# Order of VectorE's score copies and of ScalarE's query exponential in a gated-linear-attention block on one Trainium2 core

## The chip, the cores and the metric

One Trainium2 chip, and one of its cores. The metric is the device time of one execution of the whole program in microseconds (us). Engines are named as in the profile: PE (TensorE, matrix products; PEld is its weight load), DVE (VectorE), ACT (ScalarE), POOL (GpSimd), SP (SyncE, which here only issues DMAs).

## The reference, cut to what matters

The program is one layer of a hybrid decoder on 592 token columns (16 meta tokens, 512 prompt tokens, 8 sequences of 8 new tokens): an RG-LRU branch and a gated linear attention (GLA) branch run on the same normalised input, are merged by gates, and a PEER expert mixer follows. The change touches the GLA branch alone:

```python
def step(S, inp):                       # one chunk of tokens, per head
    qc, kc, vc, gc = inp
    b = jnp.cumsum(gc, axis=1)
    o = jnp.einsum('bthk,bhkv->bthv', qc * jnp.exp(b), S)
    decay = jnp.exp(jnp.where(causal, b[:, :, None] - b[:, None], -jnp.inf))
    A = jnp.einsum('btshk,bshk->bths', qc[:, :, None] * decay, kc)
    o = o + jnp.einsum('bths,bshv->bthv', A, vc)
    bl = b[:, -1]
    S = jnp.exp(bl)[..., None] * S + jnp.einsum('bshk,bshv->bhkv', kc * jnp.exp(bl[:, None] - b), vc)
    return S, o
```

The scores A of 4 heads are needed for pairs of tokens with a decay between them, the queries times exp(b), and the keys times exp(bl - b).

## The kernel before, in words

Everything runs in one block with one hand-written program per engine, and semaphores between them; each engine works strictly in the order in which its lines stand. The tokens are cut into 5 chunks (four of 128 columns, the last of 80), and data lies with channels on the 128 partitions.

**Weight tiles.** The large products come in tiles: `tile(n)` (its matmuls are line 527) multiplies one 1024 x 128 block of weights with all tokens in 48 matmuls, into one of two pairs of PSUM banks. Weights arrive by DMA in `w_raw`, and POOL splits each into a high and a low part (`w_hi`, line 451, `w_lo`, line 454). POOL splits the weights of tile n as soon as tile n - 2 is done on PE. Tiles 24 to 31 (`N_ZA` and up) give gates that ACT passes through a sigmoid and sends to DRAM (`to_dram`, line 920 and 922); tiles 32 and up (`N_R` and up) do the same with a silu.

**Scores by level.** The scores within a chunk are built in 8 levels. Level 0 is the diagonal. For level lv = 1 to 7 a chunk is cut into blocks of twice `HALF[lv - 1]` = 64, 32, 16, 8, 4, 2, 1 tokens, and queries of the second half of a block meet keys of its first half. For each level, in turn:
- DVE `diffs(lv)` (lines 1296 and 1297) writes differences of `cum`, the running sum of log decays, into `zed[lv % 2]`;
- ACT `level_exp(lv)` (line 906) takes the exponential in place;
- DVE `mults(lv)` (lines 1306 and 1307) multiplies keys and queries into it and signals `zed_done`;
- PE runs `tile(N_ZA + lv)`, then one score product per chunk (line 633), each into one of four PSUM banks (4 to 7). Such a product is called a turn. Levels 0 to 7 have 5, 4, 4, 4, 5, 5, 5 and 5 turns, numbered through from 0 to 36. So level 4 has turns 17 to 21, level 5 has 22 to 26, level 6 has 27 to 31, level 7 has 32 to 36;
- DVE `keep(lv)` (line 1317, a predicated copy under the level's mask) moves each turn from its bank into `attn` and adds one to `a_copied`.

Because there are four banks, PE waits ahead of turn t until `a_copied` is at least t - 3:

```python
                    if turn >= 4:
                        pe.wait_ge(a_copied, turn - 3)
```

DVE runs `keep(lv - 2)`, `diffs(lv)`, `mults(lv)` in the loop over lv = 3 to 7. `diffs(lv)` overwrites the buffer of level lv - 2, so it waits until the products of that level are done.

**Behind the levels.** DVE copies chunk ends into `end_cum` (lines 1338 to 1340), runs `keep(7)`, and writes the keys' differences bl - b into `zed[1]` (line 1345, which completes `zed_done` 8). ACT takes the exponential of `cum` into `zed[0]` (line 932, for the queries) and of `zed[1]` in place (line 933, for the keys). DVE multiplies them into `qk` (lines 1351 and 1353). PE meanwhile runs tiles 32 and 33 (`R_FIRST` = 2) and then waits for both multiplications, because it transposes the keys next (line 647). The chunk loop follows: per chunk a silu tile, the output products (lines 660, 663), and the state products (line 671) which DVE folds into the state (line 1406).

Of the kernel before, what the change touches and what calls it, by code (L numbers as in the profile page):

```python
# [28 lines left out]
ACT = mybir.ActivationFunctionType  # L29
# [45 lines left out]
def level_span(lv):  # L75

    hs = HALF[lv - 1]
    return (CT - 1) * P if hs > DEC else TP if hs == DEC else T


def level_tiles(lv):

    last = LAST if lv == 0 else level_span(lv) - (CT - 1) * P
    return [(c, P) for c in range(CT - 1)] + ([(CT - 1, last)] if last else [])


def turns_to(lv):

    return sum(len(level_tiles(v)) for v in range(lv + 1))


TURNS = turns_to(len(HALF))
# [12 lines left out]
def build(nc, xT, trunk, up, down, cols, masks, ident, reset, segmask, iota, wgl, wg, gates, keys, conv0, h0,  # L105
          gla0, a_dram, g_dram, s_dram, yT, conv_out, h_out, gla_p, gla_s):
    def sem(name):
        return nc.semaphore(name).__enter__()
# [12 lines left out]
    def at(name, shape, dt, off):  # L121
        return nc.alloc_sbuf_tensor_at(name, shape, dt, offset=base + off)
# [33 lines left out]
    zed = [at(f"zed{i}", [P, HEADS, T], F32, r5 + i * TB // 2) for i in range(2)]  # L156
# [7 lines left out]
    cum = at("cum", [P, HEADS, T], F32, g7 + 10240)  # L164
# [142 lines left out]
    def c_(name, k=0):  # L307
# [25 lines left out]
    diff_done, exp_done, zed_done, a_done, a_copied = (  # L333
        sem(n) for n in ("diff_done", "exp_done", "zed_done", "a_done", "a_copied"))
    end_done, qe_exp, qe_done, kT_done, k_nat_done, o_done, o_copied, u_done, s_done, kseg_done, si_done = (
        sem(n) for n in ("end_done", "qe_exp", "qe_done", "kT_done", "k_nat_done", "o_done", "o_copied", "u_done",
                         "s_done", "kseg_done", "si_done"))
# [25 lines left out]
    with blk as b:  # L363
# [459 lines left out]
        def _(act):  # L823
            A = nc.scalar.activation
# [102 lines left out]
                if 3 <= m + 2 <= 7:  # L927
                    level_exp(m + 2)

            act.wait_ge(a_done, TURNS)  # L930
            act.wait_ge(zed_done, 8)
            A(zed[0][:, :, :], cum[:, :, :], ACT.Exp).then_inc(qe_exp, 1)
            A(zed[1][:, :, :], zed[1][:, :, :], ACT.Exp).then_inc(qe_exp, 1)
            A(end_cum[:, :, 0:CT + NSEQ], end_cum[:, :, 0:CT + NSEQ], ACT.Exp).then_inc(end_done, 1)
            def state_in(s):
# [17 lines left out]
            for c in range(CT):  # L953
                w = P if c < CT - 1 else LAST
# [227 lines left out]
        def _(dve):  # L1182
# [87 lines left out]
            for c in range(CT):  # L1270
                w = P if c < CT - 1 else LAST
# [4 lines left out]
            def level_views(buf, heads, lv):  # L1276

                hs = HALF[lv - 1]
                span = level_span(lv)
                out = []  # L1280
                if span == T:
                    v = buf[:, heads, :].rearrange("p h (n b) -> p (h n) b", b=2 * hs)
                    return [(v[:, :, 0:hs], v[:, :, hs:], v[:, :, hs - 1:hs])]
                for h in range(heads.start, heads.stop):
                    v = buf[:, h, 0:span].rearrange("p (n b) -> p n b", b=2 * hs)
                    out.append((v[:, :, 0:hs], v[:, :, hs:], v[:, :, hs - 1:hs]))
                return out
# [3 lines left out]
            def diffs(lv):  # L1291
                hs = HALF[lv - 1]
                z = zed[lv % 2]
                for (z0, z1, _), (c0, c1, cm) in zip(level_views(z, all_h, lv), level_views(cum, all_h, lv)):
                    n = c0.shape[1]
                    V.tensor_tensor(z0, cm.to_broadcast([P, n, hs]), c0, ALU.subtract)
                    last = V.tensor_tensor(z1, c1, cm.to_broadcast([P, n, hs]), ALU.subtract)
                last.then_inc(diff_done, 1)

            def mults(lv):  # L1300
                dve.wait_ge(exp_done, lv)
                z = zed[lv % 2]
                for (z0, z1, _), (_, q1, _), (k0, _, _) in zip(
                        level_views(z, all_h, lv), level_views(qk, all_h, lv),
                        level_views(qk, slice(HEADS, 2 * HEADS), lv)):
                    V.tensor_tensor(z0, z0, k0, ALU.mult)  # L1306
                    last = V.tensor_tensor(z1, z1, q1, ALU.mult)
                last.then_inc(zed_done, 1)

            turn = [0]  # L1310

            def keep(lv):

                for c, w in level_tiles(lv):
                    dve.wait_ge(a_done, turn[0] + 1)
                    bank = ps[0:w, 4 + turn[0] % 4, :].rearrange("p (h t) -> p h t", h=HEADS)[:, :, 0:w]
                    V.copy_predicated(attn[0:w, c, :, 0:w],  # L1317
                                      lmask[0:w, lv, 0:w].unsqueeze(1).to_broadcast([w, HEADS, w]), bank
                                      ).then_inc(a_copied, 1)
                    turn[0] += 1  # L1320
# [6 lines left out]
            mults(1)  # L1327
            mults(2)
            keep(0)
            for lv in range(3, 8):  # L1330
                keep(lv - 2)
                dve.wait_ge(a_done, turns_to(lv - 2))
                diffs(lv)
                mults(lv)
            keep(6)

            for h in range(HEADS):
                V.tensor_copy(end_cum[:, h, 0:CT - 1], cum[:, h, 0:(CT - 1) * P].rearrange("p (c t) -> p c t", t=P)[:, :, P - 1])
# [604 lines left out]
```

## Time and profile before

| what | value |
|---|---|
| median of 3 runs | 2262.32 us (2260.19 to 2263.39) |
| the profiled execution | 2258.74 us, of which the span from first to last instruction is 2256.9 us |
| TensorE's mean granted clock | 0.994 of full speed |
| PE busy | 2207.0 us (98%) |
| DVE, ACT, POOL busy | 1483.2 us (66%), 652.2 us (29%), 1233.4 us (55%) |

Busy shares are over the whole span. The stretch that the change touches lies between 200 and 300 us from the span's start; it is read from the waits, the chain of waits (the work that ended last, followed back) and the timelines of that stretch.

### The profile page before, as it was taken

How to read it: one execution, taken by the hardware profiler on the slowest of the kernel's cores; microseconds unless marked ns; L12 is line 12 of the kernel's file. 1: busy time of each engine (PE TensorE's matmuls, PEld its weight loads, DVE VectorE, ACT ScalarE, POOL GpSimd, SP SyncE). 2: the span in 40 equal slices, each digit the busy share in tenths (PEclk: the TensorE clock that was granted, in tenths of full speed). 3: DMA queues.
4: the chain of work that ended last, by engine and by line, in shares of the span. 5: the costliest groups of instructions: out<-in, count | busy, mean ns of one | idle time of the engine just before them, and what ended most of it. 6: DMA issues, size and time to landing. Idle time of an engine off the chain costs nothing.

```text
span 2256.9 us, 39556 instructions
## 1 busy us (share of the span) xinstructions
PE 2207.0 (98%) x14900; PEld 2146.9 (95%) x14900; DVE 1483.2 (66%) x3518; ACT 652.2 (29%) x818; POOL 1233.4 (55%) x929
## 2 busy tenths in 40 slices
PE   7999999999999999999999999999999999999997
PEld 7999989999999999999999999999999999999996
DVE  6432743687765486878788878321378777777776
ACT  3212322673110011223222232322333333333322
POOL 4544333354555455677777777771136565656551
PEclk9999999999999999999999999999999999999998
DMA  6445354657998757764444443444698889898963
GB/s 207 135 145 154 120 159 148 200 165 262 319 328 277 224 162 216 214 202 132 132 131 132 129 128 128 129 128 148 246 337 314 328 316 336 295 347 301 341 231 119
DMA packets 294963, 477.71 MB, mean 212 GB/s; under 512 B 33008, under 2 KB 206192, under 8 KB 292560
## 3 DMA queue, kind: packets, MB, share of 16 engines
q1 hardware_dynamic: 203008, 285.84, 40.0%
q10 hardware_dynamic: 54992, 123.20, 14.7%
q0 software_dynamic: 36864, 67.45, 8.9%
q8 instruction: 50, 0.82, 0.2%
q14 instruction: 49, 0.40, 0.1%
HBM read 394.75 MB, written 148.75 MB: 241 GB/s over the span
## 4 chain that ended last, share of the span: by engine, by line
PE 91%; DVE 6%; DMA 1%; ACT 1%; issue 1%; ACTq 0%; DVEq 0%; POOL 0%; POOLq 0%
PE ps L527 59%; PE ps L789 27%; PE ps L633 1%; PE ps L745 1%; DMA sr<-sig_scratch 1%; PE ps L687 1%; PE ps L709 1%; DVE h_lo L1210 1%; DVE rstd L1512 0%; PE ps L699 0%; PE ps L566 0%; PE ps L660 0%; DVE attn L1317 0%; DVE o L1520 0%; DVE zed L1306 0%
## 5 line engine op out<-in xcount | busy, mean ns | idle before, releaser
L1599 DVE TENSOR_TENSOR w_lo<-w_raw,w_hi 128x1024 fp32r<-128x1024 f32 x242 | 296.6, 1226 | 394.7 <-ACT w_hi L1077 392.9
L472 POOL DMA_INDIRECT gate_table<-g_sum,g_idx x384 | 416.2, 1084 | 149.4 <-issue 126.6
L1077 ACT ACTIVATE w_hi<-w_raw 128x1024 fp32r<-128x1024 f32 x242 | 256.6, 1060 | 816.5 <-PE ps L527 522.5
L527 PE MATMUL ps<-n_hi,w_hi 128*128 128x288 f32 x2048 | 439.0, 295 | 0.3 <-POOL w_lo L454 0.3
L527 PE MATMUL ps<-n_lo,w_hi 128*128 128x288 f32 x2048 | 435.7, 294 | 0.0
L527 PE MATMUL ps<-n_hi,w_lo 128*128 128x288 f32 x2048 | 434.9, 293 | 0.0
L451 POOL TENSOR_SCALAR w_hi<-w_raw 128x1024 fp32r<-128x1024 f32 x110 | 130.1, 1183 | 462.1 <-issue 346.0
L789 PE MATMUL ps<-c_hi,w_hi 128*128 128x448 f32 x1024 | 371.9, 363 | 1.0 <-issue 0.8
L789 PE MATMUL ps<-c_hi,w_lo 128*128 128x448 f32 x1024 | 371.2, 362 | 0.0
L789 PE MATMUL ps<-c_lo,w_hi 128*128 128x448 f32 x1024 | 368.8, 360 | 0.0
L527 PEld LDWEIGHTS ps<-n_lo,w_hi 128*128 128x128 f32 x2048 | 329.6, 187 | 0.0
L479 POOL DMA_INDIRECT v_buf<-value_rows,v_idx x128 | 166.1, 1298 | 297.8 <-DVE v_sum L1808 182.4
L527 PEld LDWEIGHTS ps<-n_hi,w_hi 128*128 128x128 f32 x2048 | 327.0, 188 | 0.7 <-POOL w_lo L454 0.6
L527 PEld LDWEIGHTS ps<-n_hi,w_lo 128*128 128x128 f32 x2048 | 327.2, 188 | 0.0
L454 POOL TENSOR_TENSOR w_lo<-w_raw,w_hi 128x1024 fp32r<-128x1024 f32 x110 | 287.9, 2617 | 9.2
L527 PE MATMUL ps<-h_hi,w_hi 128*128 128x288 f32 (+1 forms) x1024 | 225.5, 301 | 4.2 <-DVE st_p L1406 2.6
L527 PE MATMUL ps<-h_lo,w_hi 128*128 128x288 f32 (+1 forms) x1024 | 221.2, 297 | 0.0
L527 PE MATMUL ps<-h_hi,w_lo 128*128 128x288 f32 (+1 forms) x1024 | 220.0, 296 | 0.0
L789 PEld LDWEIGHTS ps<-c_hi,w_lo 128*128 128x128 f32 x1024 | 192.2, 188 | 14.9
L789 PEld LDWEIGHTS ps<-c_lo,w_hi 128*128 128x128 f32 x1024 | 191.5, 187 | 13.4
L789 PEld LDWEIGHTS ps<-c_hi,w_hi 128*128 128x128 f32 x1024 | 192.2, 188 | 11.8 <-issue 1.0
L485 POOL DMA_INDIRECT s_act<-act_scratch,a_idx x128 | 170.8, 1334 | 41.3 <-issue 38.7
(289 smaller groups left out, 3183.8 us busy)
## 6 DMA issues: line engine op xcount, KB each, us to landing
value_rows<-in_down SPq DMA_DIRECT2D x128, 512.0 KB, 5.5
w_raw<-in_up SPq DMA_DIRECT2D x128, 512.0 KB
w_raw<-in_down SPq DMA_DIRECT2D x128, 512.0 KB
w_raw<-in_trunk SPq DMA_DIRECT2D x96, 512.0 KB
act_scratch<-ast ACTq DMA_DIRECT2D x128, 288.0 KB, 2.2
gate_table<-zeros SPq DMA_DIRECT2D x32, 896.0 KB, 8.1
c_act<-act_scratch ACTq DMA_DIRECT2D x16, 1792.0 KB, 17.4
c_gate<-gate_table ACTq DMA_DIRECT2D x16, 1792.0 KB, 22.7
```

What stands on the lines that cost most here:

```text
L451: nc.gpsimd.tensor_scalar(w_hi[j % 2][:, :, :], w_raw[j][:, :, :], 1.0, 1.0, ALU.mult, ALU.mult).then_inc(w_hi_done, 1)
L454: nc.gpsimd.tensor_tensor(w_lo[j % 2][:, :, :], w_raw[j][:, :, :], f(w_hi[j % 2][:, :, :]), ALU.subtract).then_inc(w_split, 1)
L472: nc.gpsimd.indirect_dma_start(g_cells, bass.IndirectOffsetOnAxis(ap=idx, axis=0), gate, None).then_inc(scattered, 16)
L479: nc.gpsimd.indirect_dma_start(v_buf[m % VB][:, :], None, v_table, bass.IndirectOffsetOnAxis(ap=v_idx[:, m:m + 1], axis=0)).then_inc(v_in[ ...
L485: nc.gpsimd.indirect_dma_start(s_act[:, m:m + 1], None, a_table, bass.IndirectOffsetOnAxis(ap=a_idx[:, m:m + 1], axis=0)).then_inc(s_act_i ...
L527: last = nc.tensor.matmul(ps[:, 2 * p + a, 0:w], wt[:, k, :], act[:, k, t0 + a * w:t0 + (a + 1) * w], start=k == 0 and part == 0, stop=k = ...
L633: last = nc.tensor.matmul(ps[0:w, 4 + turn % 4, h * P:h * P + w], z[:, zk, c * P:c * P + w], z[:, h, c * P:c * P + w], start=True, stop=True)
L687: last = nc.tensor.matmul(ps[:, 4 + 2 * g + a, 0:H2], gate_w[:, g, k, :], xc(k)[:, a * H2:(a + 1) * H2], start=True, stop=True)
L709: last = nc.tensor.matmul(ps[:, u_bank(s, hp), (h % 2) * DV:(h % 2 + 1) * DV], k_seg[s % 2][0:LAST, h * DK:(h + 1) * DK], v_nat[0:LAST, CT ...
L789: last = nc.tensor.matmul(ps[:, d, 0:TD], wt[:, k, :], rows[:, k, :], start=begin and k == 0 and part == 0, stop=end and k == KT - 1 and p ...
L1077: A(w_hi[j % 2][:, :, :], w_raw[j][:, :, :], ACT.Copy).then_inc(d_hi_done, 1)
L1599: V.tensor_tensor(w_lo[j % 2][:, :, :], w_raw[j][:, :, :], f(w_hi[j % 2][:, :, :]), ALU.subtract).then_inc(d_lo_done, 1)
```

## The change

Two orders are changed; nothing is added to or taken from what is computed.
- DVE: the first two copies of levels 4, 5 and 6 are made one step sooner, between `diffs(lv)` and `mults(lv)` of the next level; the other copies of these levels stay where they were.
- ACT: the exponential for the queries waits for the products of level 6 (the last readers of `zed[0]`) in place of those of level 7, and comes ahead of the wait for the keys' differences.

```diff
@@ -927,9 +927,9 @@
                 if 3 <= m + 2 <= 7:
                     level_exp(m + 2)
 
-            act.wait_ge(a_done, TURNS)
+            act.wait_ge(a_done, turns_to(6))
+            A(zed[0][:, :, :], cum[:, :, :], ACT.Exp).then_inc(qe_exp, 1)
             act.wait_ge(zed_done, 8)
-            A(zed[0][:, :, :], cum[:, :, :], ACT.Exp).then_inc(qe_exp, 1)
             A(zed[1][:, :, :], zed[1][:, :, :], ACT.Exp).then_inc(qe_exp, 1)
@@ -1309,9 +1309,9 @@
-            def keep(lv):
-
-                for c, w in level_tiles(lv):
+            def keep(lv, tiles=slice(None)):
+
+                for c, w in level_tiles(lv)[tiles]:
@@ -1327,12 +1327,15 @@
             keep(0)
+            early = slice(0, 2)
             for lv in range(3, 8):
-                keep(lv - 2)
+                keep(lv - 2, slice(2 if lv > 5 else 0, None))
                 dve.wait_ge(a_done, turns_to(lv - 2))
                 diffs(lv)
+                if lv > 4:
+                    keep(lv - 1, early)
                 mults(lv)
-            keep(6)
+            keep(6, slice(2, None))
```

On DVE, from level 5's differences on (`zed_78` is `zed[1]`, `zed_77` is `zed[0]`), the program before has this order:

```order
L1296 TENSOR_TENSOR zed_78<-cum 128x296x4 [waits a_done]
L1297 TENSOR_TENSOR zed_78<-cum 128x296x4
L1306 TENSOR_TENSOR zed_78<-zed_78,qk 128x296x4 [waits exp_done]
L1307 TENSOR_TENSOR zed_78<-zed_78,qk 128x296x4
L1317 COPY_PREDICATED attn<-lmask,ps 128x512 [waits a_done] x4
L1317 COPY_PREDICATED attn<-lmask,ps 16x4x16 [waits a_done]
L1296 TENSOR_TENSOR zed_77<-cum 128x592x2 [waits a_done]
L1297 TENSOR_TENSOR zed_77<-cum 128x592x2
```

and with the change this one:

```order
L1296 TENSOR_TENSOR zed_78<-cum 128x296x4 [waits a_done]
L1297 TENSOR_TENSOR zed_78<-cum 128x296x4
L1317 COPY_PREDICATED attn<-lmask,ps 128x512 [waits a_done] x2
L1306 TENSOR_TENSOR zed_78<-zed_78,qk 128x296x4 [waits exp_done]
L1307 TENSOR_TENSOR zed_78<-zed_78,qk 128x296x4
L1317 COPY_PREDICATED attn<-lmask,ps 128x512 [waits a_done] x2
L1317 COPY_PREDICATED attn<-lmask,ps 16x4x16 [waits a_done]
L1296 TENSOR_TENSOR zed_77<-cum 128x592x2 [waits a_done]
L1297 TENSOR_TENSOR zed_77<-cum 128x592x2
```

Two of level 4's five copies (turns 17 and 18) have moved ahead of level 5's multiplications; levels 6 and 7 have the same pattern, with turns 22 and 23, and 27 and 28.

On ACT, behind the last two sigmoid tiles, the order of instructions is the same and their waits differ. The program before:

```order
L920 ACTIVATE stg<-ps 128x576 [waits sig_stored,tile_done]
L922 DMA sig_scratch<-stg 128x576 [waits pair_free1]
L932 ACT_TABLE_LOAD [waits zed_done]
L932 ACTIVATE zed_77<-cum 128x2368 [waits a_done]
L933 ACTIVATE zed_78<-zed_78 128x2368
```

and with the change:

```order
L920 ACTIVATE stg<-ps 128x576 [waits sig_stored,tile_done]
L922 DMA sig_scratch<-stg 128x576 [waits pair_free1]
L931 ACT_TABLE_LOAD
L931 ACTIVATE zed_77<-cum 128x2368 [waits a_done]
L933 ACTIVATE zed_78<-zed_78 128x2368 [waits zed_done]
```

The wait for the keys' differences has moved from the table load behind the queries' exponential.

## Rows read from the trace of the kernel before

**Rows 1.** The page: PE's busy time, and the chain that ended last by engine
```profile
PE 2207.0 (98%) x14900; PEld 2146.9 (95%) x14900; DVE 1483.2 (66%) x3518; ACT 652.2 (29%) x818; POOL 1233.4 (55%) x929
...
PE 91%; DVE 6%; DMA 1%; ACT 1%; issue 1%; ACTq 0%; DVEq 0%; POOL 0%; POOLq 0%
```
**Rows 2.** Waits, 190 to 300 us: us in total, times, longest
```profile
ACT L932 <- DVE zed L1345: 7.4, 1, 7.4
...
PE ps L633 <- DVE attn L1317: 4.5, 1, 4.5
...
PE ps L647 <- DVE qk L1353: 2.2, 1, 2.2
```
**Rows 3.** Timeline of PE, at turn 21: start, us, operation, idle before
```profile
249.31 0.39 PE L633 MATMUL ps<-zed 128*16 128x16 f32 x8 [4.55 <-DVE attn L1317]
```
**Rows 4.** Chain of waits, 240 to 300 us: start us, us, what
```profile
241.43 1.31 DVE zed L1297
...
249.71 7.76 PE ps L527 x48
257.46 4.14 PE ps L633 x40
261.60 6.42 PE ps L527 x48
...
283.33 3.27 DVE zed L1345 x12
...
286.67 1.28 ACT L932
...
287.96 2.19 ACT zed L932
...
290.18 2.10 DVE qk L1351
...
292.77 4.83 DVE qk L1353
```
**Rows 5.** Windows: stretch, length, busy PE PEld DVE ACT POOL, PE's clock, DMA
```profile
247.00:249.30 2.30, 0.00 (x0) 0.00 (x0) 2.30 (x4) 1.28 (x1) 0.00 (x0) 0.92 0.79 216
249.30:250.50 1.20, 1.19 (x11) 1.15 (x12) 1.20 (x3) 0.00 (x0) 0.00 (x0) 0.50 0.99 355
```
**Rows 6.** Timeline of DVE, levels 5 and 6
```profile
244.98 2.35 DVE L1306 TENSOR_TENSOR zed<-zed,qk 128x1184 f32<-128x1184 f32 x1 [2.25 <-ACT zed L906]
...
248.55 2.64 DVE L1317 COPY_PREDICATED attn<-lmask,ps 128x512 f32<-128x512 uint8 x5
...
260.18 0.74 DVE L1317 COPY_PREDICATED attn<-lmask,ps 128x512 f32<-128x512 uint8 x1 [0.15 <-PE ps L633]
```
**Rows 7.** Timeline of POOL, splitting weights
```profile
243.72 2.36 POOL L454 TENSOR_TENSOR w_lo<-w_raw,w_hi 128x1024 fp32r<-128x1024 f32 x1
257.65 1.98 POOL L451 TENSOR_SCALAR w_hi<-w_raw 128x1024 fp32r<-128x1024 f32 x1 [11.57 <-issue]
259.71 2.38 POOL L454 TENSOR_TENSOR w_lo<-w_raw,w_hi 128x1024 fp32r<-128x1024 f32 x1
...
290.46 4.64 POOL L454 TENSOR_TENSOR w_lo<-w_raw,w_hi 128x1024 fp32r<-128x1024 f32 x1
```
**Rows 8.** Timeline of ACT, last sigmoid tile and the keys' exponential
```profile
278.62 0.65 ACT L920 ACTIVATE stg<-ps 128x576 f32<-128x576 f32 x1 [9.66 <-PE ps L527]
...
290.05 2.16 ACT L933 ACTIVATE zed<-zed 128x2368 f32<-128x2368 f32 x1
```
**Rows 9.** Chain of waits, 340 to 375 us
```profile
345.43 0.88 PE ps L671 x4
...
358.41 3.71 PE ps L671 x8
362.12 7.84 PE ps L527 x48
```
**Rows 10.** Chain of waits, 300 to 760 us
```profile
521.98 19.08 DMA sr<-sig_scratch
```

## The prediction

> **What bounds the kernel now.** I read the page first. PE is busy for 98% of the span and carries 91% of the chain that ended last [rows 1]. So time can only be won where PE stands still or runs at a reduced clock, and all other work matters only as far as it makes PE wait. Next I read the waits of the stretch that the change touches, 190 to 300 us [rows 2]. PE waits there twice: once, for 4.5 us, on a copy of line 1317, and once, for 2.2 us, on line 1353, the keys' multiplication. ACT waits 7.4 us for the keys' differences before it begins the queries' exponential; that matters only through the second PE wait. The timeline says where the first wait lies: ahead of eight small 128x16 matmuls at 249.31 [rows 3]. Only level 4 has a last chunk of 16 columns, so this is turn 21. It needs a_copied of 18, that is, the copy of turn 17. PE itself was ready at 249.31 - 4.55 = 244.76.
>
> **Step 1: the early copies.** Before, the copy of turn 17 stands behind both multiplications of level 5, and these stand behind their exponential. The difference instruction ends at 241.43 + 1.31 = 242.74 [rows 4]. DVE then idles 2.25 us for ACT, multiplies from 244.98 on, and begins its five copies at about 248.6 [rows 6]. PE resumes at once. With the change two of the copies come at 242.74. Their products are there by then or nearly: the 32 matmuls of turns 17 to 20 fill the 3.6 us up to 244.76, so turn 17 is done at about 242.1 and turn 18 at about 242.9. A copy costs about 0.65 (five, one of them small, in 2.64 [rows 6]), so the pair ends at about 244.3. That is inside the 2.25 us in which DVE idled for the exponential, so the copies cost nothing: the exponential is their cover, and if it were gone they would cost 1.3 us. The wait of **4.55 us** goes, since turn 17 is copied 1 us before PE asks.
>
> The clock goes with it. At the end of that idle time the granted clock falls: 0.92 in the window up to 249.3, and 0.50 in the next, which is the lower level of 1.2 GHz against 2.4 [rows 5]. The tile that follows takes 7.76 us, where the next takes 6.42 with the same 48 matmuls [rows 4]. That is **1.34 us** more. Without the idle time I expect no fall here.
>
> **What is late next.** PE is now 5.9 us sooner, and DVE must keep up. A level takes PE 6.42 + 4.14 = 10.56 us [rows 4]. Level 4's products end at 244.76 + 0.39 = 245.15, so PE wants level 5 at 251.6, level 6 at 262.1 and level 7 at 272.7. DVE ends level 5's multiplications at 248.6, as before. For level 6 it needs three copies (at most 1.7), two differences (2.6, by 1.31 each), the exponential (2.19, from the same 128x2368 shape in rows 4), and two multiplications (2.6). The sum is 9.1, and what POOL adds. POOL is seen to hold up a multiplication: the one at 244.98 takes 2.35 in place of some 1.3 beside POOL's 243.72 [rows 6, 7]. It does not hold up a copy: the one at 260.18 takes its usual 0.74 in the middle of POOL's 259.71 [rows 6, 7]. This matters, since it is copies that are moved. With up to 2.4 from POOL level 6 is ready between 257.7 and 260.1, at least 2 us before PE asks; level 7, reckoned from the late end, at 271.6, still 1.1 before. Turns 26, 31 and 36, the other fifth turns, need the copies of turns 22, 27 and 32; the first two are now early ones. The waits that the early copies add in front of levels 6 and 7 (for turns 23 and 28, about 2 us into PE's products, so at 253.6 and 264.2) end before or within 1 us of the exponentials, which I cost at nothing out of the same slack. POOL itself idles 11.57 us before one split [rows 7], so weights are no limit. Copies of level 7 are PE-bound and shift whole.
>
> **Step 2: the queries' exponential.** Before, the path is serial: keys' differences to 286.60, table load 1.28, queries' exponential 2.19, queries' multiplication from 290.18, keys' multiplication from 292.77 to 297.60 [rows 4]. In the shifted program all up to the differences ends 5.9 sooner, at 280.7. The last sigmoid tile leaves ACT at 278.62 + 0.65 - 5.9 = 273.4 [rows 8], the DMA issue behind it takes some 0.35, and the table load and exponential end at 277.3: 3.4 us before the differences. What hides them is ACT's own wait of 7.4 us [rows 2]. Then DVE multiplies the queries at 280.7 (2.5), while ACT takes the keys' exponential (2.16 [rows 8]) to 282.9. The keys' multiplication runs from 283.3 to 285.8. The 4.83 of before are inflated: POOL's split at 290.46 lasted 4.64, since the queries' multiplication held it back, and then held back the keys' [rows 4, 7]. Should POOL's two splits (1.05 and 2.36 undisturbed) both stand in the way, it ends at 289.2. PE, which ended tile 33 at about 295.5, now ends it at 289.6. So the wait of **2.21 us** goes whole, and no more than that can be won. The three loads behind the exponentials stay behind them on ACT's queue, and come sooner.
>
> **Sum.** 4.55 + 1.34 + 2.21 = 8.1 us. The profiled execution took 2258.74, so it would give 2250.6. It is 3.6 below the median of the runs shown; against the median of 2262.32 the forecast is **2254.2**. Everything behind 300 us is started by PE's progress, so I let the 8.1 pass to the end whole.
>
> **Bounds of what no row shows.** The clock. At 358 it falls with no idle time before it: line 671's eight matmuls take 3.71 where half as many took 0.88 with another chunk, and the tile behind takes 7.84 [rows 9]. Against 1.8 and 6.6 that is some 3.2 us. Whether this fall stays the same when all comes 8 us sooner can't be read. Its bound in one direction is that it goes (2251.0), in the other that it grows by as much (2257.4); I take no change, by the one row.
>
> **Rivals.**
> (a) *The first clock fall is not in every execution.* It came late in the idle time, so a small difference in timing could spare it; then most runs have only 6.8 to win, which gives 2255.5. The Trainium skill, in "TensorE: Matmul & The Clock Gate", Part 1, says that the moment of the clock's change varies from run to run of one kernel; by that rule the median would be the 2255.5 of this rival. The trace is one execution and neither bears it out nor speaks against it.
> (b) *POOL holds up the keys' multiplication so long that PE still waits 2.2 us.* Only 0.4 us lie between my worst end and PE. This gives 2256.4. The Trainium skill ("SBUF — State Buffer", "Who interferes with whom") says that a VectorE instruction with two SBUF inputs and a GpSimd instruction that reads SBUF exclude each other for a whole instruction, whichever starts first. The trace agrees with 4.64 and 4.83 [rows 4, 7], and by the rule this rival is open.
> (c) *The stall moves.* PE waits for DVE at levels 6 and 7, by 1 to 2 us each, and may lose clock again. This gives 2257 to 2260. For it: slack of only 1.1 in the worst reckoning. Against: in before, POOL adds 0.9 to 1.05 a level, not 2.4.
> (d) *The gain is given back downstream*, say at the 19.08 us for which the chain waits on the load of the silu gates at 522 [rows 10]; if that load ended at a fixed time, set by other DMA traffic, nothing would be won: 2262.3. The change having no effect on PE is the same case. Against: that traffic is itself issued as PE goes on.
> (e) *Slower.* The early copies make level lv's multiplications wait for PE's products of level lv - 1, and DVE becomes the bound of levels 5 to 7. If the copies weren't hidden (1.3) and both of POOL's splits fell in the way (3.4), a round would take 1.7 + 2.6 + 2.2 + 1.3 + 2.6 + 3.4 = 13.8, 3.2 more than PE's 10.56. Over three levels, less the 2 us of slack, PE would lose 7.6 us, and the clock three times, by 1.34 to 3.2: 11.6 to 17.2 on top of the forecast, 2266 to 2271. It decides from about 2.7 us lost per level on. Against: DVE's present round, from 248.6 to 258.6, is 10.
>
> **How the numbers follow.** 0.2%, 4.5 us, is about what a measurement of this kernel can tell from no change. Chances: the forecast 0.62; (a) 0.12; (b) 0.09; the fall at 358 going away 0.03; (c) 0.06; (d) 0.05; (e) 0.03. Below 2257.8 lie the first four and a third of (c): faster 0.88. The rest of (c) and (d) are within 0.2%: 0.09. Slower is (e): 0.03. The range reaches down to 2251.0, the bound of the clock, and up to (b) with the 2.1 us by which the runs of before lie from their median: 2258.5. It leaves out (d), (e) and half of (c).
>
> **What would show it.** Right: no wait of PE on line 1317 ahead of the 128x16 matmuls; the tile behind them at 6.4 us, with the clock at 1.00; levels 5 to 7 with no wait; the queries' exponential over before the keys' differences are; line 647 starting right behind tile 33; PE at the chunk loop 8.1 us sooner. Wrong: a PE wait on line 1306 or 1307, on 1317 at a later turn, or still on the keys' multiplication; a new fall of the clock between 200 and 300 us; or a gap after 300 us that has grown.

## The result, and the profile after

The changed program took 2248.88 us in the median of 5 runs (2247.81 to 2252.56), the one before 2262.71 in the median of its 5. The ratio is 0.9947 (95% interval 0.9936 to 0.9958). A second comparison on another occasion gave 2250.37 against 2260.66, ratio 0.9953 (0.9939 to 0.9966). So the change wins 13.8 us in the first comparison and 10.3 in the second, where 8.1 was forecast, and both times lie below the range, which ended at 2251.0.

The chain of waits of the changed program, 240 to 300 us (start us, us, what), answers to rows 4:

```profile
239.96 3.87 PE ps L633 x40
243.83 6.53 PE ps L527 x48
250.35 4.14 PE ps L633 x40
254.50 6.42 PE ps L527 x48
260.92 4.14 PE ps L633 x40
265.06 6.42 PE ps L527 x48
271.48 4.14 PE ps L633 x40
275.62 12.79 PE ps L527 x96
288.40 0.44 PE ps L647 x4
288.84 6.34 PE ps L527 x48
```

PE now runs through. Level 4's five turns are one piece of 3.87 us, where PE stood still for 4.55 ahead of the last [rows 3]. The tile behind them takes 6.53 in place of 7.76 [rows 4]. The key transposes (line 647) begin as the 96 matmuls of tiles 32 and 33 end. In this stretch nothing but PE is on the chain.

The timeline of DVE in levels 6 and 7 of the changed program, to set beside rows 6:

```profile
248.73 1.37 DVE L1296 TENSOR_TENSOR zed<-cum 128x1184 f32<-128x1184 f32 x1
250.03 1.37 DVE L1297 TENSOR_TENSOR zed<-cum 128x1184 f32<-128x1184 f32 x1
251.34 1.59 DVE L1317 COPY_PREDICATED attn<-lmask,ps 128x512 f32<-128x512 uint8 x2
253.65 2.37 DVE L1306 TENSOR_TENSOR zed<-zed,qk 128x1184 f32<-128x1184 f32 x1 [0.73 <-ACT zed L906]
255.94 1.38 DVE L1307 TENSOR_TENSOR zed<-zed,qk 128x1184 f32<-128x1184 f32 x1
```

The two early copies stand between differences and multiplications, and DVE still idles 0.73 us for the exponential behind them: they are covered. Level 6 is ready at 255.94 + 1.38 = 257.3, and PE asks for it with its first product at 260.9. One multiplication takes 2.37 in place of 1.38, beside a split on POOL from 252.40 to 254.77: 1.0 us.

The timelines of ACT at the two last exponentials, of the changed program, beside rows 8:

```profile
273.84 2.18 ACT L931 ACTIVATE zed<-cum 128x2368 f32<-128x2368 f32 x1
279.52 2.19 ACT L933 ACTIVATE zed<-zed 128x2368 f32<-128x2368 f32 x1 [3.49 <-DVE zed L1348]
```

and of DVE behind them, beside the last two of rows 4:

```profile
279.40 2.61 DVE L1354 TENSOR_TENSOR qk<-qk,zed 128x2368 f32<-128x2368 f32 x1
281.94 2.61 DVE L1356 TENSOR_TENSOR qk<-qk,zed 128x2368 f32<-128x2368 f32 x1
```

The queries' exponential is over 3.5 us before the keys' differences. Both multiplications run undisturbed, and the keys' one, 4.83 before, ends at 284.5, almost 4 us before PE needs it.

**One measure for all runs.** To compare profiles I take one stretch, called the stretch from here on: from the first score product of level 1 (line 633) to the first gate product of line 687. It holds all that the change touches, and the chunk loop behind it. In the view of one line, "210.1 to 275.4" are the starts of its first and its last instruction. The changed program:

```profile
L633 PE MATMUL ps<-zed x256: 176/275/275, 210.1 to 275.4; 128*128 128x128 f32 x112, 128*80 128x80 f32 x12, 128*16 128x16 f32 x4
...
L687 PE MATMUL ps<-xc,gate_w x8: 412/412/413, 360.3 to 362.0; 128*128 128x296 f32 x8
```

and the program before:

```profile
L633 PE MATMUL ps<-zed x256: 187/275/275, 211.3 to 282.5; 128*128 128x128 f32 x112, 128*80 128x80 f32 x12, 128*16 128x16 f32 x4
...
L687 PE MATMUL ps<-xc,gate_w x8: 412/412/413, 369.8 to 371.5; 128*128 128x296 f32 x8
```

For the changed program that is 360.3 - 210.1 = 150.2 us; for the profiled execution of before, 369.8 - 211.3 = 158.5. The difference, 8.3, is the forecast's 8.1 almost exactly. The spans differ by 10.9. The other 2.6 lie outside the stretch: 1.2 ahead of it and 1.4 behind it, where PE's wait for the mixing of the branches alone was 2.3 longer (5.6 us before, 3.3 after). The question is whether these are scatter, and why the medians differ by more.

### The profile page after: what moved, and what is told of

Read it like the earlier page. It is cut to its first block, busy times and chain, and to the rows that moved or that the text cites. A ratio compares the mean times of both kernels' runs of the same rounds, so it can differ in the third digit from the quotient of the medians.

```text
span 2246.0 us, 39555 instructions
## 1 busy us (share of the span) xinstructions
PE 2205.3 (98%) x14900; PEld 2146.2 (96%) x14900; DVE 1481.6 (66%) x3518; ACT 652.3 (29%) x818; POOL 1237.0 (55%) x929
## 4 chain that ended last, share of the span: by engine, by line
PE 95%; DVE 3%; DMA 1%; ACT 1%; ACTq 0%; issue 0%; DVEq 0%; POOL 0%; POOLq 0%
PE ps L527 62%; PE ps L789 27%; PE ps L633 1%; PE ps L745 1%; PE ps L687 1%; PE ps L709 1%; DMA zsa<-sig_scratch 1%; DVE h_lo L1210 1%; PE ps L699 0%; PE ps L660 0%; PE ps L566 0%; DVE st_p L1409 0%; PE ps L671 0%; PE ps L663 0%; DVE hn_raw L1234 0%
```

## The experiments

There are three theories. A: the local loss (what the two waits and the clock behind them cost within the stretch) is what the one profile showed, and the rest is scatter. B: the local loss is usually larger than in that profile, because the clock falls more often or for longer. C: the program meets the loads at 520 us at another moment and wins there.

**The program before, three more times** (no edit).

> The program before, unchanged, to see how far executions of one program differ. Theory A (the two local waits and one clock fall are worth 8 us, and what the change won beyond that is scatter between executions and a downstream load): same time within 0.2%, and its profile shows again 4.5 us before turn 21, 1.3 us lost by the clock behind it, 2.2 us before the key transposes, but the total time between its parts (the first 200 us, the stretch at 520 to 575) moves by 1 to 3 us. Theory B (the local loss is usually larger than in the profiled execution): this profile shows the clock down for longer behind turn 21, or also behind the second wait, so that the stretch 240 to 300 us costs 9.5 us or more over undisturbed work.

> The program before, unchanged, for one more profile of it. Theory B (clock falls of differing length, 1.3 to 2.8 us behind turn 21 and 0 to 2 us behind the second wait): the stretch from the first product of level 1 to the first product of line 687 lies between 158 and 163 us, against 150.2 in every profile of the changed program. Theory A: 158.5 again.

> As the run before it. With four profiles of the program before, their mean stretch less 150.2 should equal the measured gain of 10.3 us if all of the gain is local; 8.3 if the rest was scatter.

The first gave 2261.33 in the median of 10 against 2260.66, ratio 1.0002 (0.9993 to 1.0012). The stretch took 162.3, 161.2 and 162.6 us in the three profiles, where the first had 158.5. The chain of waits of the last of them shows why:

```profile
248.65 8.74 PE ps L527 x48
...
261.52 6.42 PE ps L527 x48
...
297.65 0.94 PE ps L647 x4
298.59 7.61 PE ps L527 x48
...
360.16 3.71 PE ps L671 x8
363.87 9.07 PE ps L527 x48
```

and its clock, by windows (stretch, length, busy PE PEld DVE ACT POOL, PE's clock, DMA):

```profile
247.00:248.20 1.20, 0.00 (x0) 0.00 (x0) 1.20 (x3) 0.53 (x1) 0.00 (x0) 0.50 0.97 263
...
297.60:299.00 1.40, 1.35 (x7) 1.38 (x8) 0.93 (x1) 0.37 (x1) 1.32 (x2) 0.58 1.01 318
299.00:301.00 2.00, 2.00 (x10) 2.00 (x9) 0.00 (x0) 0.23 (x1) 1.87 (x1) 0.50 0.91 305
```

The idle times are the same 4.5 and 2.2 us. But the tile behind the first takes 8.74 (8.63 and 9.01 in the other two) in place of 7.76: the clock is down for longer. And there is a second fall, behind the 2.2 us wait, which the first profile lacks: there the same tile had 6.38 us, and the window 299 to 301 of that profile has a clock of 1.00. Here transposes and tile take 0.94 + 7.61, 1.8 more than 0.44 + 6.34 after. The fall of the clock at the last chunk's products, near 358 [rows 9], which all programs have, costs 1.2 us more in two of the four (the tile behind takes 9.04 and 9.07 in place of 7.84).

The windows also show why the first price varies. In all four profiles PE stands still for the same 4.6 us, but the clock falls 2.7 to 4.2 us into that time. It then stays at 0.50 for some 3.4 us in the first profile (248.9 to 252.3) and for some 6.8 us in each of the other three (in this one 246.6 to 253.4). What lies within the idle time costs nothing; the rest slows the tile. And the first profile was a rare one: its mean clock was 0.994, and of the 70 later executions of this program only 3 reach that, while the other 67 have 0.991 to 0.993. All 10 of the changed program have 0.994 or 0.995.

**The program after again** (no edit).

> The changed program again, on the chip of the other runs. Theory A: its gain on the program before falls between 8 and 11 us, its local part 8.1 again in the profile. Theory B: 12 to 14 us again, with the profile of the replica of before showing the larger local loss. Theory C: 12 to 14 us, with the local part at 8 and the rest between 500 and 700 us.

2250.37, 10.3 us under. The stretch: 150.1. The mean stretch of before over four profiles is 161.15, so the local gain is 11.0 on average, which accounts for the 10.3. Of these 11.0, 0.6 is the fall near 358, longer in two of the four; no run tells whether the change has a part in that. The rest of the span is 2097.3 in the mean before and 2096.3 in the mean of two after. So C is not borne out. PE's wait for the mixing was 5.6, 2.7, 5.8 and 2.9 us in the four profiles of before, 3.3 and 2.5 in the two after, and 5.4 and 3.0 in two variants of the changed program further below that have the same stretch of 150.2. It scatters by some 3 us whatever the program.

**Each part alone.** The copies without ACT's part:

```diff
-            act.wait_ge(a_done, turns_to(6))
-            A(zed[0][:, :, :], cum[:, :, :], ACT.Exp).then_inc(qe_exp, 1)
-            act.wait_ge(zed_done, 8)
+            act.wait_ge(a_done, TURNS)
+            act.wait_ge(zed_done, 8)
+            A(zed[0][:, :, :], cum[:, :, :], ACT.Exp).then_inc(qe_exp, 1)
```

> Only DVE's early copies; ACT's exponentials wait as before. Theory A: 5.9 us under the program before (4.55 + 1.34), since the 2.2 us wait on the keys' multiplication stays. Theory B: 8 us or more under it. Theory C (the rest was won downstream, because the program now meets the loads at 520 us at another moment): anything from 5.9 to 11, and the extra shows in its profile behind 500 us as a shorter wait of PE on line 1508.

2254.33 against 2260.66, 6.3 us under, ratio 0.9969 (0.9957 to 0.9981). The stretch is 154.0. The chain of waits:

```profile
286.65 4.83 DVE qk L1356
...
291.61 0.63 PE ps L647 x4
292.24 7.89 PE ps L527 x48
```

The second wait and its fall of the clock (7.89) stay: 2.2 + 1.7 = 3.9, and 154.0 is 3.8 over 150.2. Measured from before, the time alone lies nearer to A's 5.9 than to B's 8. Measured from the changed program, it is 4.0 over 2250.37, where A allows 2.2.

ACT's part without the copies (the program before with the first hunk of the change alone):

> Only ACT's part: the queries' exponential waits for level 6 and comes before the wait for the keys' differences; DVE's copies as before. Theory A: 2.2 us under the program before, stall and clock fall at turn 21 unchanged. Theory B: 4 us or more under it, because a clock fall behind the second wait goes too. The sum of this gain and that of the copies alone should be that of both.

2257.85, 2.8 us under, ratio 0.9983 (0.9974 to 0.9992). PE's wait ahead of the transposes is gone, and so is the fall behind it (0.44 and 6.33 us). The time, with an interval of 1.8 to 5.9 us, can't tell A's 2.2 from B's 4. In its profile the tile behind turn 21 took 9.19 us, the longest of all, so the stretch is 157.4; that execution was also the slowest of its eleven. The two parts alone sum to 9.1 of 10.3; the interval of each is wider than the difference.

**The idle time filled.** The program before, with constant products on PE where it idles:

```diff
+                    if turn == 21:
+                        pe.wait_ge(pair_free[(N_ZA + 5) % 2], (N_ZA + 5) // 2 + 1)
+                        for _d in range(20):
+                            nc.tensor.matmul(ps[:, 2 * ((N_ZA + 5) % 2), 0:P], ones[:, :], ones[:, :],
+                                             start=True, stop=True)
                     if turn >= 4:
                         pe.wait_ge(a_copied, turn - 3)
```

> The program before, with 20 extra matmuls of constants (about 0.224 us each, 4.5 us in all) on PE ahead of turn 21, into banks that the next tile overwrites, so that PE works through the idle time. Nothing that waits is shortened. If the clock falls because PE idles there, the tile behind takes 6.5 us in place of 7.8 to 9.2 and the program is 1.3 to 2.8 us under the one before (about 2 in the median), with the wait still in place as work. If the fall has nothing to do with the idle time, the time stays and the tile still takes 7.8 or more.

Half of this held. With PE at work the clock stays up, and the tile behind takes 6.4. But the time did not fall: 2262.62 against 2260.69, ratio 1.0005 (0.9996 to 1.0014). Its chain of waits shows what took over (the numbers of PE's and DVE's lines are 5 higher than before; 1322 is the copy, 638 the score product):

```profile
247.69 2.58 DVE attn L1322 x5
...
258.65 2.89 DVE attn L1322 x5
...
269.90 0.65 DVE attn L1322
...
270.60 0.80 PE ps L638 x8
```

and the timeline of PE there:

```profile
259.35 0.80 PE L638 MATMUL ps<-zed 128*80 128x80 f32 x8 [0.51 <-DVE attn L1322]
...
270.60 0.80 PE L638 MATMUL ps<-zed 128*80 128x80 f32 x8 [0.50 <-DVE attn L1322]
```

PE, faster by the clock, waits again at turns 26 and 31, 0.5 us each. From turn 21 to turn 31 the chain is DVE's and ACT's, round after round. So in the order of before 1 us of the clock's loss can't be won by the clock alone: DVE's round takes its place. This does not account for the whole time. The profiled execution was the fastest of its eleven (2259.41), and its stretch of 160.0 is 1.2 under the mean of before. Why the median shows no such gain stays open.

Both gaps filled (10 more such products, into the banks of tile 34, behind tile 33 and ahead of PE's waits for the last copies and for the keys' multiplication):

> The same, and 10 more such matmuls (2.2 us) in the second idle time, ahead of the key transposes. Theory B (the median of before loses clock behind the second wait too, in some executions): another 0.5 to 1.5 us under the run with one gap filled, the tile behind the transposes at 6.4 us, and a smaller spread of the times; the stretch from the first score product of level 1 to the first gate product of line 687 takes 150.2 + 4.6 + 2.2 = 157 us where the changed program takes 150.2. Theory A (the second wait costs 2.2 us and no more): same as with one gap filled.

2259.04 against 2260.69, 1.65 us under, ratio 0.9993 (0.9984 to 1.0002), so not clear of no change. The stretch is 158.5, where 157 was expected; the two waits of 0.5 at turns 26 and 31 are 1.0 of the excess. The tile behind the transposes takes 6.33, and 7.89 in the run with one gap filled. So in these two profiles it is the idle time that lets the clock fall behind the second wait. The spread of times did not shrink (2254.8 to 2262.0).

**Which copies.** Early copies for level 4 alone:

```diff
-                keep(lv - 2, slice(2 if lv > 5 else 0, None))
+                keep(lv - 2, slice(2 if lv == 6 else 0, None))
...
-                if lv > 4:
+                if lv == 5:
...
-            keep(6, slice(2, None))
+            keep(6)
```

> The changed program with early copies for level 4 alone; levels 5 and 6 as before. If the stall only moves to the next fifth turn, PE waits about 3 us on line 1317 ahead of turn 26 and the clock falls there, so the time is 4 to 6 us over the changed program. If level 4 was the whole matter (as the profile of before, with no wait at turn 26, might suggest), it equals the changed program.

2256.56, some 6 us over the changed program and 4.1 under before, ratio 0.9980 (0.9971 to 0.9989). The timeline of PE:

```profile
259.30 1.35 PE L633 MATMUL ps<-zed 128*80 128x80 f32 x8 [4.02 <-DVE attn L1317]
```

This is turn 26: the stall of turn 21 has moved on by one level, whole, and with it the fall of the clock (1.35 in place of 0.80, and 7.34 for the tile behind). The profile of before, with no wait at turn 26, hides that DVE's next round is too slow as well; the waits of 0.5 at turns 26 and 31 with the idle time filled show the same.

One early copy per level in place of two (`slice(0, 1)`, and 1 for 2 in the other two slices):

> One early copy per level in place of two. Turn 21 needs only the copy of turn 17, so the fifth turns are served alike and the wait for the second product ahead of the multiplications is gone. If the second early copy does nothing, same time as the changed program within 0.2%, PE with no wait at any turn. If it is needed (for turn 22 and the like), a new PE wait on line 1317 shows at the first turn of levels 5 to 7.

2250.89, ratio 0.9950 (0.9937 to 0.9964), stretch 150.2, no wait of PE at any turn. The second early copy wins nothing that can be measured.

Four early copies (`slice(0, 4)`, and 4 for 2):

> The changed program with four early copies per level in place of two, so that DVE's multiplications wait for PE's fourth product of the level before. This doubles the wait that the slower rival named. If DVE has the slack that the forecast reckoned (2 to 3 us a level), PE still waits nowhere and the time is the changed program's within 0.2%. If the round closes (products 4.1, copies and multiplications 3.3 to 6), PE waits at the first product of levels 5 to 7 and the time is 2 to 8 us over it.

2249.81, ratio 0.9957 (0.9943 to 0.9971), stretch 150.2, no wait of PE at any turn. The timeline of DVE in level 6:

```profile
250.92 0.74 DVE L1317 COPY_PREDICATED attn<-lmask,ps 128x512 f32<-128x512 uint8 x1 [1.12 <-PE ps L633]
...
253.60 0.74 DVE L1317 COPY_PREDICATED attn<-lmask,ps 128x512 f32<-128x512 uint8 x1 [0.16 <-PE ps L633]
254.23 1.37 DVE L1306 TENSOR_TENSOR zed<-zed,qk 128x1184 f32<-128x1184 f32 x1
255.53 1.38 DVE L1307 TENSOR_TENSOR zed<-zed,qk 128x1184 f32<-128x1184 f32 x1
```

DVE now waits for PE's products, and multiplies later than the exponential would let it, and the multiplications are still done at 255.53 + 1.38 = 256.9, before PE asks at 260.5. Rival (e) had more than 3 us of room.

**A fall without idle time.** The last chunk's output products (lines 660 and 663, 80 and 16 columns) and state products (line 671, 16 rows) are narrower than those of the other chunks. In the profile of before PE works without a gap from 348.3 on, and yet the clock falls near 358. This run is the changed program with the last chunk's silu tile, which is dense work, between that chunk's output products and its state products:

```diff
-                if c in R_AT:
+                if c in R_AT and c < CT - 1:
                     tile(N_R + R_FIRST + R_AT.index(c))
...
                 last.then_inc(o_done, 1)
+                if c == CT - 1:
+                    tile(N_R + R_FIRST + R_AT.index(c))
                 pe.wait_ge(k_nat_done, c + 1)
```

> The changed program with the silu tile of the last chunk moved from before that chunk's output products to between its output products and its state products. In all profiles so far the clock falls to 0.50 at these narrow products with no idle time before them, and costs about 3.4 us (3.5 in place of 1.8 us for line 671, 8.1 in place of 6.5 for the tile behind). If a stretch of dense work between the two groups of narrow products keeps the clock up, that goes, less up to 1.9 us for which PE must now wait on the state update ahead of the output products: 1.5 us under the changed program, clock 1.00 there. If narrow products alone aren't the cause, 0 to 2 us over it.

2247.82 us, ratio to before 0.9943 (0.9929 to 0.9956); the intervals of the changed program and of this one overlap almost wholly. The stretch is 150.1, the same. The chain of waits:

```profile
342.60 9.04 PE ps L527 x48
351.63 1.92 PE ps L673 x8
353.55 6.55 PE ps L527 x48
```

The state products (here line 673) now take 1.92 and the tile behind them 6.55, but the tile put between takes 9.04: the fall has moved ahead of it and costs 2.5, and the wait on the state update 0.7. The expected 1.5 us were not won. It is not a better version. Nor does it settle the cause: PE had stood still for those 0.7 us just ahead of the output products during which the clock fell. The size of this fall is not fixed either: with early copies for level 4 alone the two groups took 1.92 and 8.04, 1.7 us less together than 3.52 and 8.12.

## Why the prediction was wrong

Direction and mechanism were right, the size was not.
- **Bound and places.** Right. PE's two waits were the two costs, and both parts remove them whole.
- **Step 1, 4.55 us.** Right: the early copies lie under the exponential, as said.
- **Step 1, the clock, 1.34 us.** This term was mis-sized. It was read from one execution, against the tile after next (6.42); the same tile without a fall takes 6.53, so that execution itself lost 1.2. In the three further profiles of before it is 2.1 to 2.5 us (8.63, 8.74 and 9.01 against 6.53), and 2.7 in that of ACT's part alone. The mean over the four profiles of before is 2.0. And 1 us of it could not be won by itself, since DVE's round would have taken its place; the change wins it because it also has turns 22 and 27 copied early.
- **Step 2, 2.21 us, "and no more than that can be won".** This is the step that failed: the price of the clock behind the second wait was put at nothing. Behind the second wait the clock falls as well, in three of four profiles of before, in that of the copies alone, and in that with one gap filled, for 1.7 to 1.8 us; over the four profiles of before the mean, transposes and tile together, is 1.4. The profiled execution was the exception.
- **The sum.** Against its own execution it was right: 8.1 forecast, 8.3 in the stretch. The prediction saw that this execution lay 3.6 us under the median and carried the gap over as if it were the same in both programs. It was in part the missing falls of the clock: the four stretches are 158.5, 161.2, 162.3 and 162.6. With the mean prices the sum would have been 4.55 + 2.0 + 2.2 + 1.4 = 10.2, and the second comparison has 10.3. That 8.1 agrees with its own execution shows that this one was read rightly. That its clock terms would hold for the others had no ground, and they did not.
- **Rival (a)** had the sign the wrong way round: it let the fall be absent in most executions. In the five profiles with this stall the clock fell 2.7 to 4.2 us into the idle time, and the tile behind took 7.76 to 9.19 us for one and the same 4.55, so the varying moment allows more loss as well as less. The Trainium skill ("TensorE: Matmul & The Clock Gate", Part 1) says that the moment of the clock's change varies from run to run. The runs agree.
- **What is late next.** Right. DVE was ready 3 to 4 us before PE, for example at 257.3 against 260.9, and POOL added 1.0, not 2.4. Rivals (b), (c) and (e) did not occur. (d) did not either: the rest of the span is as long as before.
- **The fall at 358.** It stayed (3.52 and 8.12 after, against 3.71 and 7.84 [rows 9]), as taken, though its size varies from profile to profile.

What stays open: the first comparison has 13.8 us, the second 10.3. Of the 3.5 between them 2.0 lie with the program before (a median of 2262.7 in the first, 2260.1 to 2260.7 later) and 1.5 with the changed one. The intervals overlap, and no run tells what these 3.5 us are.

## What to carry to other kernels

A stall in the busiest engine has a second price, the clock behind it, and one profiled execution gives only one draw of that price: where that execution lies well under the median, look for what it lacked and widen the range towards more gain too. With a ring of buffers (here the four banks) the first stall masks the later ones, as it gives the late engine time; repairing one place only moves it, so follow the ring through all levels. A copy that frees a buffer belongs in the time in which its engine waits anyway, and one copy per level was enough here.

## What was not expected of the hardware

The same 4.5 us of idle time made the tile behind it 1.2 to 2.7 us longer, and the same 2.2 us cost 0 or 1.7 to 1.8, from one execution to the next. With constant products in the idle time the clock stayed at 1.00. One stay at 0.50 lasted some 3.4 or some 6.8 us behind the same wait. The fall near 358 comes with PE busy throughout, and dense work put between the narrow products moved it ahead and did not remove it: in that run the clock was at 0.50 during the whole of a dense tile's first 5 us.
